# Modulation vectors of a diffusion trunk as float32 products in four 32-column strips

## The chip, the core and the metric

The kernel runs on one core of one Trainium2 chip. A core has five engines with their own instruction streams: TensorE (PE in the profile, its weight loads PEld), VectorE (DVE), ScalarE (ACT), GpSimd (POOL) and SyncE (SP), which here issues all transfers (DMA). The metric is the time of one execution in microseconds (us), the median of several runs; lower is better. TensorE has two clock levels, 1.2 and 2.4 GHz; the profile gives the granted clock as a share of the higher one.

## The reference

Two layers of a transformer-like trunk on 1,024 sample tokens and 128 context tokens (9 tiles of 128 rows), width 1,024, all in float32. Each layer is a mixer (attention and mLSTM, or RG-LRU and GLA) and a feed-forward part. Ahead of each of the four sub-layers the normalized input is scaled and shifted per column, and behind each the normalized output is multiplied by a gate. Those vectors are the *modulation*, and they are what the change is about:

```
mod = silu(c) @ ada_w[l] + ada_b[l]         # c: (2, 1024) sample and context; ada_w[l]: (1024, 6144)
shift, scale, gate = six parts of 1024      # three for the mixer, three for the feed-forward part
modulate(x) = rms_norm(x, g) * (1 + scale) + shift
residual    = x + gate * rms_norm(y, g)
```

So 2 layers x 6,144 columns are wanted, each a dot product over 1,024 rows for two right-hand sides. The matrices are 2 x 24 MB and are read once. The first thing needed is shift and scale of layer 0 (its columns 0 to 2,047); the other 10,240 columns are wanted only after the in-projection.

## The kernel before

Nothing is scheduled automatically: every engine has its program, in the order of the code, and semaphores order them. The stages that matter here, in order:

- **Constants**, then **norm stage** (`norm_sync`, `norm_tensor`, `norm_scalar`, `norm_vector`). SP loads four blocks of 512 columns of ada_w (`col_load`), the first group of in-projection weights (W0) and the first two token tiles. For the modulation, PE multiplies silu(c) as stationary operand (128 x 2) with 512 columns as moving operand, 8 products per block (`col_tensor`, L238); VectorE copies the 2 x 512 result (L254), PE turns it into columns (`col_turn`, L247), VectorE adds the bias (L260). Then for each of 9 tiles t: PE turns the normalized tile (`turn`, L428), VectorE modulates it (`modulate`, L501), ScalarE rounds it to the high part (`high`, L460) and computes the statistics of tile t+2 (`x_norm`, L340), VectorE normalizes tile t+2 (`norm`, L493) and then subtracts for the low part (`low`, L508), and PE multiplies high and low parts with group 0 (`unit`, 24 products, L439). The weights are split the same way: ScalarE makes the high part (`split_high`, L580), GpSimd the low part (`split_low`, L591). ScalarE's order is `split_high(0)`, `x_norm(0)`, `x_norm(1)`.
- **In-projection 0** (`proj_*`): PE does units of 24 products (L662, L665) for groups 1 to 5, 9 or 12 units each, ScalarE empties a bank (L717), SP stores it (L751, L753). Between units, at places given by FIRST_PRODUCT and PRODUCT_EVERY, lie 18 slots of modulation: for 512 columns each, VectorE scales and adds the 8 x 2 pieces of raw weights on its own (`ada_latent`, L296, L298) and PE sums over the partitions by 8 products with a column of ones (`ada_products`, L307). The small computations on the mLSTM gates (`gates_*`) are tied to the same slot numbers.
- **mLSTM stage**, then **attention stage**. The last 1,024 columns (a gate of layer 1) are done by `col_tensor` again: block 4 at the end of the mLSTM stage, block 5 between the first score products of the attention (`att_tensor`), where `col_turn`, `col_copy`, `col_keep` follow. An engine barrier (`next_stage`) lies between the two stages.

Of the kernel before, what the change touches and what calls it, by code (L numbers as in the profile page):

```python
# [13 lines left out]
ALU = mybir.AluOpType  # L14
# [4 lines left out]
P = 128  # L19
D = 1024  # L20
KD = D // P
# [52 lines left out]
def trunk(nc, A):  # L74
    st = ExitStack()
    with st:
# [59 lines left out]
        ada_raw = Region(SCR0, END)("ada_raw", [P, 2, 4096])  # L136

        ada_acc = Region(gate_row_at, AT0)("ada_acc", [P, 2, 2, 512])
# [10 lines left out]
        ada_in = [[early_of(f"ada_in{s}{h}") for h in range(2)] for s in range(2)]  # L149
        ada_first_in = [sem_of(f"ada_first_in{r}") for r in range(4)]  # L150
        ada_part = early_of("ada_part")
        ada_sum = [early_of(f"ada_sum{s}") for s in range(2)]
        ada_kept = [early_of(f"ada_kept{s}") for s in range(2)]
# [29 lines left out]
        def const_gpsimd(pool):  # L183
            nc.gpsimd.memset(ones[:, :], 1.0).then_inc(const_ready, 1)
            nc.gpsimd.memset(eps[:, :], EPS).then_inc(const_ready, 1)
            nc.gpsimd.memset(ident[:, :], 0.0).then_inc(const_ready, 1)
            pool.wait_ge(const_ready, 3)
            nc.gpsimd.affine_select(out=ident[:, :], in_=ident[:, :], compare_op=ALU.not_equal, fill=1.0,
                                    base=0, pattern=[[-1, P]], channel_multiplier=1).then_inc(const_ready, 1)
# [5 lines left out]
        def silu_vector(dve, chain):  # L195
# [3 lines left out]
            nc.vector.tensor_tensor(silu_c[:, :, :], silu_c[:, :, :], silu_t[:, :, :], ALU.mult).then_inc(silu_ready, 1)  # L199
# [5 lines left out]
        COLUMNS = [(0, 512 * n) for n in range(4)] + [(1, 5120), (1, 5632)]  # L205
        N_FIRST = 4
        col_first = Region(AT0, WT0)("col_first", [P, N_FIRST, KD, 512])
        col_later = Region(WT0, RAW0)("col_later", [P, 2, KD, 512])
        col_row = [Region(WT0 + (64 + 2 * s) * K, RAW0)(f"col_row{s}", [2, 512]) for s in range(2)]
        row_at = AT0 + 4 * KD * T - 4 * K  # L210
        col_row += [Region(row_at + 2 * K * s, row_at + 2 * K * (s + 1))(f"col_row_late{s}", [2, 512]) for s in range(2)]
        col_in = [early_of(f"col_in{s}") for s in range(2)]
        col_sum, col_copied, col_turned, col_kept = (early_of(n) for n in ("col_sum", "col_copied", "col_turned", "col_kept"))

        def col_raw(n):
            return col_first[:, n, :, :] if n < N_FIRST else col_later[:, 1 - n % 2, :, :]

        def col_line(n):
            return col_row[n % 2 if n < N_FIRST else 2 + n % 2]

        def col_bank(n):
            return 5 if n < N_FIRST else 6 + n % 2

        def col_load(sp, n):
            l, at = COLUMNS[n]
            arrived = ada_first_in[n] if n < N_FIRST else col_in[n % 2]
            sp.dma_start(col_raw(n), ada_v[l][:, :, at:at + 512]).then_inc(arrived, 16)

        def col_tensor(pe, n, part=range(KD)):
            if part[0] == 0:  # L230
                if n < N_FIRST:
                    pe.wait_ge(ada_first_in[n], 16)
                else:
                    pe.wait_ge(col_in[n % 2], 16)
                if n >= 2:
                    pe.wait_ge(col_copied, n - 1)
            for k in part:
                mm = nc.tensor.matmul(psum[0:2, 6 + n % 2, :], silu_c[:, k, :], col_raw(n)[:, k, :], start=(k == 0), stop=(k == KD - 1))  # L238
            if part[-1] == KD - 1:
                mm.then_inc(col_sum, 1)  # L240

        def col_turn(pe, n):
            pe.wait_ge(col_copied, n + 1)
            if n:
                pe.wait_ge(col_kept, n)
            for m in range(4):
                mm = nc.tensor.transpose(psum[:, col_bank(n), 8 * (n % 2) + 2 * m:8 * (n % 2) + 2 * m + 2], col_line(n)[:, m * P:(m + 1) * P], ident[0:2, 0:2])  # L247
            mm.then_inc(col_turned, 1)

        def col_copy(dve, n):  # L250
            dve.wait_ge(col_sum, n + 1)
            if n >= 2:
                dve.wait_ge(col_turned, n - 1)
            nc.vector.tensor_copy(col_line(n)[:, :], psum[0:2, 6 + n % 2, :]).then_inc(col_copied, 1)  # L254

        def col_keep(dve, n):
            l, at = COLUMNS[n]
            c = at // P
            dve.wait_ge(col_turned, n + 1)
            nc.vector.tensor_tensor(modc[:, l, c:c + 4, :], psum[:, col_bank(n), 8 * (n % 2):8 * (n % 2) + 8].rearrange("p (n s) -> p n s", s=2), ada_bias[:, l, c:c + 4, :], ALU.add).then_inc(col_kept, 1)  # L260
# [7 lines left out]

        SLOTS = 18
        def slot_source(q):
            l, at = (0, 2048 + 512 * q) if q < 8 else (1, 512 * (q - 8))
            return l, at

        def slot_raw(q):
            return ada_raw[:, q % 2, :]

        def ada_load(sp, q, h):
            l, at = slot_source(q)  # L280
            rows = slot_raw(q).rearrange("p (k n) -> p k n", k=KD)
            if q >= 2:
                sp.wait_ge(ada_part, 2 * KD * (q - 2) + KD * (h + 1))
            sp.dma_start(rows[:, 4 * h:4 * h + 4, :], ada_v[l][:, 4 * h:4 * h + 4, at:at + 512]).then_inc(ada_in[q % 2][h], 16)

        def ada_latent(dve, q):
            s, raw = q % 2, slot_raw(q)
            dve.wait_ge(ada_sum[s], q // 2)
            for k in range(KD):
                if k % 4 == 0:  # L290
                    dve.wait_ge(ada_in[s][k // 4], 16 * (q // 2 + 1))
                for who in range(2):
                    acc, w, c = ada_acc[:, s, who, :], raw[:, k * 512:(k + 1) * 512], silu_c[:, k, who:who + 1]
                    if k:
                        dve.wait_ge(ada_part, 2 * KD * q + 2 * k + who - 1)
                        nc.vector.scalar_tensor_tensor(acc, w, c, acc, ALU.mult, ALU.add).then_inc(ada_part, 1)  # L296
                    else:
                        nc.vector.tensor_scalar(acc, w, c, None, ALU.mult).then_inc(ada_part, 1)  # L298

        def ada_products(pe, q):  # L300
            s = q % 2
            pe.wait_ge(ada_kept[s], q // 2)
            pe.wait_ge(ada_part, 2 * KD * (q + 1))
            for who in range(2):
                for m in range(4):
                    at = 256 + 2 * m + who
                    mm = nc.tensor.matmul(psum[:, 6 + s, at:at + 1], ada_acc[:, s, who, m * P:(m + 1) * P], ones[:, 0:1], start=True, stop=True)  # L307
            mm.then_inc(ada_sum[s], 1)

        def ada_keep(dve, q):  # L310
# [3992 lines left out]
```

## Time and profile before

| | |
|---|---|
| median of 3 runs | 3076.02 us (3073.73 to 3084.77) |
| span of the profiled execution | 3072.7 us |
| its granted clock, mean | 0.979 |
| PE busy | 2905.5 us (95%) |
| DVE busy | 2025.2 us (66%) |

The profile is one execution of its own. Its span goes from the first to the last instruction; a run's time also holds what lies around it. The page gives no separate total for the profiled execution; the fastest run is 1.1 us above the span, the median 3.3 us.

### The profile page before, as it was taken

What the parts mean: (1) busy time and instruction counts of PE and PEld (TensorE: products, weight loads), DVE (VectorE), ACT (ScalarE), POOL (GpSimd) and SP (SyncE); (2) the same over time, 40 slices, a digit from 0 to 9 for tenths busy, and PEclk for the clock granted to TensorE, in tenths of its full rate; (3) what the DMA queues carried; (4) which work ended last, traced back from release to release, by engine and by line L of the source; (5) the groups of instructions that cost most, each with busy time, mean ns of one, the idle gap of its engine ahead of it and who ended that gap; (6) DMA issues with size and microseconds to landing.
All of it is one profiled execution on the core that took longest, in us unless ns stands there. A gap on an engine that the chain in (4) does not pass through costs nothing.

```text
span 3072.7 us, 41618 instructions
## 1 busy us (share of the span) xinstructions
PE 2905.5 (95%) x16227; PEld 2485.9 (81%) x16227; DVE 2025.2 (66%) x2480; ACT 1242.7 (40%) x2079; POOL 1426.1 (46%) x1004
## 2 busy tenths in 40 slices
PE   7999987999899999999998999989899999999998
PEld 3898876676689999978877888867789999978877
DVE  3679777544568444478886557669878444488886
ACT  2311155576653322233324377644553322233322
POOL 1121055567434444488870212157534544488870
PEclk9999989999999999999999999989999999999999
DMA  5566665100221332332251332342222223332241
GB/s 208 177 201 225 203 195 158 38 1 28 69 98 68 102 114 91 134 117 90 85 178 62 104 117 103 107 147 63 84 100 73 102 101 105 134 117 79 97 178 62
DMA packets 230881, 346.83 MB, mean 113 GB/s; under 512 B 32118, under 2 KB 124318, under 8 KB 230686
## 3 DMA queue, kind: packets, MB, share of 16 engines
q1 hardware_dynamic: 230686, 344.17, 33.5%
q8 instruction: 130, 2.13, 0.3%
q14 instruction: 65, 0.53, 0.1%
HBM read 259.18 MB, written 84.94 MB: 112 GB/s over the span
## 4 chain that ended last, share of the span: by engine, by line
PE 66%; POOL 11%; DVE 10%; issue 5%; ACT 5%; DMA 2%; SPq 1%; PEldq 0%; POOLq 0%; ACTq 0%; DVEq 0%; PEld 0%
PE psum L1002 19%; PE psum L1194 9%; PE psum L662 7%; POOL d_slot L1134 6%; PE psum L2966 5%; PE psum L1299 3%; PE psum L1647 3%; PE psum L665 3%; PE psum L1176 2%; PE psum L439 2%; PE psum L2609 1%; PE psum L829 1%; PE psum L2590 1%; PE psum L2591 1%; DVE ada_acc L296 1%
## 5 line engine op out<-in xcount | busy, mean ns | idle before, releaser
L1194 PE MATMUL psum<-d_slot 128*128 128x512 f32 x2016 | 468.2, 392 | 8.6 <-DVE yacc L1239 3.8
L1194 PEld LDWEIGHTS psum<-d_slot 128*128 128x128 f32 x2016 | 379.6, 189 | 93.0 <-DVE yacc L1239 5.4
L1002 PE MATMUL psum<-AT,w_slot 128*128 128x288 f32 x2688 | 369.1, 296 | 5.3 <-ACT u_s L1379 2.9
L1002 PEld LDWEIGHTS psum<-AT,w_slot 128*128 128x128 f32 x2688 | 362.5, 189 | 5.7 <-POOL w_slot L967 5.7
L1134 POOL TENSOR_TENSOR d_slot<-down_a,d_slot 128x512 fp32r<-128x512 f32 x168 | 300.6, 1814 | 71.8 <-ACT d_slot L1125 71.6
L591 POOL TENSOR_TENSOR WT<-RAW,WT 128x1024 fp32r<-128x1024 f32 (+3 forms) x30 | 111.5, 3740 | 427.7 <-ACT WT L580 427.7
L662 PE MATMUL psum<-WT,AT 128*128 128x512 f32 (+1 forms) x1296 | 282.5, 378 | 4.1 <-ACT stage L717 4.1
L1002 PE MATMUL psum<-s_hi,w_slot 128*128 128x288 f32 x1344 | 269.0, 295 | 3.3 <-issue 1.7
L662 PEld LDWEIGHTS psum<-WT,AT 128*128 128x128 f32 x1296 | 231.6, 190 | 46.9 <-ACT stage L717 4.3
L967 POOL TENSOR_TENSOR w_slot<-RAW,w_slot 128x512 fp32r<-128x512 f32 x112 | 155.8, 1402 | 224.2 <-ACT w_slot L963 224.2
L1002 PEld LDWEIGHTS psum<-s_hi,w_slot 128*128 128x128 f32 x1344 | 215.4, 188 | 4.1 <-issue 2.1
L2966 PE MATMUL psum<-WT,AT 128*128 128x512 f32 x864 | 206.3, 398 | 2.8 <-POOL WT L3148 2.5
L1460 DVE SCALAR_TENSOR_TENSOR hid<-hid 128x576 f32<-128x576 f32 x112 | 133.5, 1192 | 112.1 <-ACT hid L1379 109.2
L1002 PE MATMUL psum<-s_lo,w_slot 128*128 128x288 f32 x672 | 198.3, 295 | 0.0
L2966 PEld LDWEIGHTS psum<-WT,AT 128*128 128x128 f32 x864 | 164.0, 192 | 37.7 <-POOL WT L3148 2.7
L1125 ACT ACTIVATE d_slot<-down_a 128x1024 fp32r<-128x1024 f32 x84 | 89.0, 1059 | 253.6 <-PE psum L1194 140.4
L967 POOL TENSOR_TENSOR w_slot<-t,w_slot 128x512 fp32r<-128x512 f32 x84 | 128.1, 1526 | 122.2 <-ACT w_slot L963 122.2
L296 DVE SCALAR_TENSOR_TENSOR ada_acc<-ada_raw,silu_c,ada_acc 128x512 f32<-128x512 f32 x252 | 168.8, 742 | 16.3 <-DMA ada_raw<-ada_w 16.3
L665 PE MATMUL psum<-AT,WT 128*128 128x384 f32 (+1 forms) x936 | 171.8, 342 | 0.9 <-POOL WT L591 0.9
L717 ACT ACTIVATE stage<-psum 128x512 f32<-128x512 f32 (+3 forms) x93 | 49.3, 531 | 294.2 <-PE psum L662 194.3
L665 PEld LDWEIGHTS psum<-AT,WT 128*128 128x128 f32 (+1 forms) x936 | 160.0, 184 | 9.5 <-POOL WT L591 1.3
L2709 DVE TENSOR_REDUCE stats<-psum 128x1 f32<-128x1280 f32 x64 | 95.2, 1491 | 107.0 <-PE psum L2569 107.0
(481 smaller groups left out, 6057.9 us busy)
## 6 DMA issues: line engine op xcount, KB each, us to landing
RAW<-ffn_w SPq DMA_DIRECT2D x40, 1024.0 KB, 6.6
ada_raw<-ada_w SPq DMA_DIRECT2D x36, 1024.0 KB, 6.0
hidden<-hid SPq DMA_DIRECT2D x56, 576.0 KB, 2.8
down_a<-hidden SPq DMA_DIRECT2D x48, 512.0 KB, 6.1
RAW<-ffn_w SPq DMA_DIRECT2D x48, 512.0 KB, 7.1
RAW<-w_in_even SPq DMA_DIRECT2D x5, 2048.0 KB, 8.2
RAW<-w_in_odd SPq DMA_DIRECT2D x5, 2048.0 KB, 8.0
mix_x<-x_all SPq DMA_DIRECT2D x18, 512.0 KB, 3.3
```

The source lines that it names most:

```text
L296: nc.vector.scalar_tensor_tensor(acc, w, c, acc, ALU.mult, ALU.add).then_inc(ada_part, 1)
L591: ins = nc.gpsimd.tensor_tensor(WT[:, g % 2, 1, sl], RAW[:, sl], WTf[:, g % 2, 0, sl], ALU.subtract)
L662: mm = nc.tensor.matmul(psum[:, s, 0:width], AT[:, a, k, rows_], wt(g, b, width)[:, k, :], start=first, stop=last)
L665: mm = nc.tensor.matmul(psum[0:feats, s, 0:TB], wt(g, a, width)[:, k, cols_], AT[:, b, k, s * TB:(s + 1) * TB], start=first, stop=last)
L967: nc.gpsimd.tensor_tensor(w_slot[p][:, 1, :, :], w_source(p, g), w_slot[p][:].bitcast(F32)[:, 0, :, :], ALU.subtract).then_inc(f_low, 1)
L1002: mm = nc.tensor.matmul(psum[:, bank + b, 0:HB], w_slot[p][:, w, k, :], TOKENS[p][x][:, k, b * HB:(b + 1) * HB], start=(begins and k == 0 ...
L1134: ins = nc.gpsimd.tensor_tensor(d_slot[n % 3][:, part, 1, k, :], src[:, k, :], d_slot_f[n % 3][:, part, 0, k, :], ALU.subtract)
L1194: mm = nc.tensor.matmul(psum[:, D_RING[q % 3] + pair % 2, :], slot[:, 0, x, k, pair * P:(pair + 1) * P], slot[:, 1, w, k, :], start=(k == ...
L1299: mm = nc.tensor.matmul(psum[:, DOWN_BANK[n % 8], :], H1[:, 1 - g % 2, a, m, (u // 2) * P:(u // 2 + 1) * P], w2[b][:, m, (u % 2) * 512:(u ...
L1460: nc.vector.scalar_tensor_tensor(h, h, 0.0, h, ALU.max, ALU.mult).then_inc(h_ready, 1)
L2709: nc.vector.tensor_reduce(neg_max[:, n % 2, u:u + 1], psum[:, b:b + 3, :].rearrange("p b n -> p (b n)")[:, 0:KEYS], AX.X, ALU.max, negate= ...
L2966: mm = nc.tensor.matmul(psum[:, 2 * s + h, :], AT[:, a, k, t * P:(t + 1) * P], wt(8 * l + N_GROUPS + h, b, 512)[:, k, :], start=(k == 0 an ...
```

## The change

All 12,288 columns are now float32 products on PE, in six pieces of 2,048 columns, and each piece in four pairs of row blocks (`mod_load`, 2 MB each). silu(c) is padded with zeros from 2 to 32 columns (`silu_w`), and for each row block four products of 512 columns are issued whose results go to partitions 0-31, 32-63, 64-95 and 96-127 of one bank (`mod_tensor`). One copy (128 x 512), four full 128 x 128 turns and one addition finish a piece. The first piece is computed ahead of the first tile, the other five in 20 slots between the units of in-projection 0; the blocks behind it in the mLSTM and attention stages are gone, and so is VectorE's part. In the norm stage the token tiles are loaded first, `turn(0)` stands behind the second of four pairs, and `low(t)` comes ahead of `norm(t + 2)`. The gate computations are tied to slots three further on.

```diff
-        def ada_latent(dve, q):
...
-            for k in range(KD):
...
-                        nc.vector.scalar_tensor_tensor(acc, w, c, acc, ALU.mult, ALU.add).then_inc(ada_part, 1)
...
+        SUPERS = 6
+        PAIRS = KD // 2
+        STRIPS = 4
+        MOD_BANK, MOD_TURN_BANK = 4, 5
...
+        def mod_load(sp, i):
+            l, at = super_at(i // PAIRS)
+            q = i % PAIRS
+            if i >= PAIRS + 2:
+                sp.wait_ge(mod_used, i - 1)
+            sp.dma_start(mod_raw(i), ada_v[l][:, 2 * q:2 * q + 2, at:at + 2048]).then_inc(mod_arrived(i)[0], 16)
+
+        def mod_tensor(pe, i):
+            n, q = i // PAIRS, i % PAIRS
+            pe.wait_ge(*mod_arrived(i))
+            if q == 0 and n:
+                pe.wait_ge(mod_row, n)
+            for k in range(2):
+                for j in range(STRIPS):
+                    mm = nc.tensor.matmul(psum[32 * j:32 * j + 32, MOD_BANK, :], silu_w[:, 2 * q + k, :], mod_raw(i)[:, k, 512 * j:512 * j + 512],
+                                          start=(q == 0 and k == 0), stop=(q == PAIRS - 1 and k == 1))
+            mm.then_inc(mod_used, 1)
+
+        def mod_turn(pe, n):
...
+                mm = nc.tensor.transpose(psum[:, MOD_TURN_BANK, m * P:(m + 1) * P], mod_line[:, m * P:(m + 1) * P], ident[:, :])
...
+            nc.vector.tensor_copy(mod_line[:, :], psum[:, MOD_BANK, :]).then_inc(mod_row, 1)
...
-            col_load(sp, 0)
-            col_load(sp, 1)
-            load_group(sp, 0)
-            col_load(sp, 2)
             x_load(0)
             x_load(1)
-            col_load(sp, 3)
+            mod_load(sp, 0)
+            mod_load(sp, 1)
+            load_group(sp, 0)
+            mod_load(sp, 2)
+            mod_load(sp, 3)
...
-            turn(0)
+            for i in range(PAIRS):
+                mod_tensor(pe, i)
+                if i == 1:
+                    turn(0)
+            mod_turn(pe, 0)
...
                 modulate(t)
+                low(t)
                 if t + 2 < TILES:
                     norm(t + 2)
-                low(t)
...
-        FIRST_LOAD, FIRST_PRODUCT, PRODUCT_EVERY = 2150, 2850, 1180
+        LATER = PAIRS * (SUPERS - 1)
+        FIRST_PRODUCT, PRODUCT_EVERY = 1500, 1040
+        GATES_BEHIND = 3
...
-                        ada_products(pe, q)
-                        gates_tensor(pe, q)
+                        mod_tensor(pe, PAIRS + q)
+                        if q and q % PAIRS == 0:
+                            mod_turn(pe, q // PAIRS)
+                        gates_tensor(pe, q - GATES_BEHIND)
...
-            pe.wait_ge(num_kept, 2 * TILES)
-            col_tensor(pe, N_FIRST)
...
-                if u % 2:
-                    col_tensor(pe, N_FIRST + 1, range(2 * u - 2, 2 * u + 2))
```

The first place is the program of PE at the start of the norm stage. Before (col_first is raw ada_w, mix_n a normalized tile, WT and AT the split operands of a unit):

```order
L238 MATMUL psum<-col_first,silu_c 2x512 x16
L247 MATMUL psum<-ident,col_row_71 128x2 x4
L238 MATMUL psum<-col_first,silu_c 2x512 x8
L247 MATMUL psum<-ident,col_row_72 128x2 x4
L238 MATMUL psum<-col_first,silu_c 2x512 x8
L247 MATMUL psum<-ident,col_row_71 128x2 x4
L247 MATMUL psum<-ident,col_row_72 128x2 x4
L428 MATMUL psum<-ident,mix_n_77 128x128 x8
L428 MATMUL psum<-ident,mix_n_78 128x128 x8
L439 MATMUL psum<-WT,AT 128x512 x24
```

And of the change, the same place:

```order
L239 MATMUL psum<-mod_first,silu_w 32x512 x16
L375 MATMUL psum<-ident,mix_n_73 128x128 x8
L239 MATMUL psum<-mod_first,silu_w 32x512 x16
L248 MATMUL psum<-ident,mod_line 128x128 x4
L375 MATMUL psum<-ident,mix_n_74 128x128 x8
L386 MATMUL psum<-WT,AT 128x512 x24
```

The number of products stays 32; the turn of tile 0 now stands ahead of the second half of them instead of behind all.

The second place is PE in in-projection 0, from its first modulation product on. Before:

```order
L662 MATMUL psum<-WT,AT 128x272 x216
L665 MATMUL psum<-AT,WT 128x384 x24
L307 MATMUL psum<-ones,ada_acc 128x1 x8
L665 MATMUL psum<-AT,WT 128x384 x72
L307 MATMUL psum<-ones,ada_acc 128x1 x8
L665 MATMUL psum<-AT,WT 128x384 x48
L307 MATMUL psum<-ones,ada_acc 128x1 x8
```

And of the change:

```order
L603 MATMUL psum<-WT,AT 128x272 x120
L239 MATMUL psum<-ada_raw,silu_w 32x512 x8
L603 MATMUL psum<-WT,AT 128x272 x96
L239 MATMUL psum<-ada_raw,silu_w 32x512 x8
L606 MATMUL psum<-AT,WT 128x384 x72
L239 MATMUL psum<-ada_raw,silu_w 32x512 x8
L606 MATMUL psum<-AT,WT 128x384 x48
L239 MATMUL psum<-ada_raw,silu_w 32x512 x8
L606 MATMUL psum<-AT,WT 128x384 x72
L239 MATMUL psum<-ada_raw,silu_w 32x512 x8
L248 MATMUL psum<-ident,mod_line 128x128 x4
```

Each slot still has 8 products, of 512 columns instead of one, and there are 20 slots for 18; the first now lies inside the first group of units.

The third place is VectorE in the norm loop; of the change:

```order
L452 TENSOR_SCALAR mix_v<-psum,pre_scale,modc 128x128 x8
L459 TENSOR_TENSOR AT<-mix_v,AT 128x8x128
L444 TENSOR_SCALAR mix_n_73<-mix_x_71,stats 128x1024
L452 TENSOR_SCALAR mix_v<-psum,pre_scale,modc 128x128 x8
L459 TENSOR_TENSOR AT<-mix_v,AT 128x8x128
```

Before, the rows of the second and third kind stood the other way round.

## Rows read from the trace of the kernel before

**Rows 1.** The page: busy time, share of the span and instructions of each engine.

```profile
PE 2905.5 (95%) x16227; PEld 2485.9 (81%) x16227; DVE 2025.2 (66%) x2480; ACT 1242.7 (40%) x2079; POOL 1426.1 (46%) x1004
```

**Rows 2.** Windows: stretch, length, busy of each engine, clock, DMA share, GB/s.

```profile
150.00:388.00 238.00, 234.96 (x1243) 208.09 (x1241) 189.54 (x312) 37.44 (x56) 29.33 (x3) 0.99 0.62 209
```

**Rows 3.** Timeline, norm stage's start: start us, us, engine, instruction, idle before.

```profile
12.89 16.05 PE L238 MATMUL psum<-col_first,silu_c 128*2 128x512 f32 x32 [12.89 <-DMA col_first<-ada_w]
...
23.62 3.62 ACT L580 ACTIVATE WT<-RAW 128x4096 fp32r<-128x4096 f32 x1 [17.51 <-DMA RAW<-w_in_even]
...
27.39 8.83 POOL L591 TENSOR_TENSOR WT<-RAW,WT 128x4096 fp32r<-128x4096 f32 x1 [25.69 <-ACT WT L580]
...
32.06 4.71 DVE L493 TENSOR_SCALAR mix_n<-mix_x,stats 128x1024 f32<-128x1024 f32 x1 [2.33 <-ACT stats L342]
...
36.98 7.03 PE L238 MATMUL psum<-col_first,silu_c 128*2 128x512 f32 x16 [0.41 <-DMA col_first<-ada_w]
...
46.46 2.64 DVE L501 TENSOR_SCALAR mix_v<-psum,pre_scale,modc 128x128 f32<-128x128 f32 x8 [0.72 <-PE psum L428]
...
49.24 1.94 PE L428 MATMUL psum<-ident,mix_n 128*128 128x128 f32 x8 [2.90 <-DVE mix_v L501]
...
53.86 7.78 PE L439 MATMUL psum<-WT,AT 128*128 128x512 f32 x24 [2.67 <-DVE AT L508]
```

**Rows 4.** Timeline, the norm loop: one period, and its end.

```profile
77.27 5.71 PE L439 MATMUL psum<-WT,AT 128*128 128x512 f32 x24 [0.74 <-issue]
...
79.94 1.06 ACT L460 ACTIVATE AT<-mix_v 128x1024 fp32r<-128x1024 f32 x1 [3.65 <-DVE mix_v L501]
...
82.64 0.75 DVE L493 TENSOR_SCALAR mix_n<-mix_x,stats 128x1024 f32<-128x1024 f32 x1 [2.73 <-ACT stats L342]
82.81 1.03 PE L428 MATMUL psum<-ident,mix_n 128*128 128x128 f32 x8
...
83.31 1.22 DVE L508 TENSOR_TENSOR AT<-mix_v,AT 128x1024 fp32r<-128x1024 f32 x1
...
84.63 5.69 PE L439 MATMUL psum<-WT,AT 128*128 128x512 f32 x24 [0.78 <-issue]
...
103.13 3.17 DVE L508 TENSOR_TENSOR AT<-mix_v,AT 128x1024 fp32r<-128x1024 f32 x1 [1.13 <-ACT AT L460]
...
117.40 18.32 PE L662 MATMUL psum<-WT,AT 128*128 128x272 f32 x144
```

**Rows 5.** In-projection 0: group of L307, PE's waits, and one slot in the chain.

```profile
L307 PE MATMUL psum<-ones,ada_acc 128*128 128x1 f32 x288 | 33.3, 245 | 2.6 <-DVE ada_acc L296 2.6
...
PE psum L662 <- ACT stage L717: 4.1, 1, 4.1
...
PE psum L307 <- DVE ada_acc L296: 2.6, 2, 2.3
...
197.70 1.68 PE psum L307 x16
```

**Rows 6.** Timeline of the GLA stage: products on half the array's rows, and their weight loads.

```profile
2045.09 0.71 PE L3998 MATMUL psum<-gl_kqk 64*128 64x128 f32 x8
...
2045.08 0.52 PEld L3998 LDWEIGHTS psum<-gl_kqk 64*128 64x128 f32 x8 [0.42 <-issue]
```

**Rows 7.** Timeline from the end of the mLSTM stage into the attention.

```profile
527.73 0.33 SPq L2190 DMA_DIRECT2D new_C<-C_n  x1
...
530.25 8.22 PE L238 MATMUL psum<-col_later,silu_c 128*2 128x512 f32 x16
...
538.70 1.42 PE L2569 MATMUL psum<-kS,qS 128*128 128x512 f32 x6 [0.23 <-PEq L163]
539.57 2.89 DVE L2709 TENSOR_REDUCE stats<-psum 128x1 f32<-128x1280 f32 x2 [11.87 <-PE psum L2569]
...
549.26 0.69 DVE L2716 CAST m_q<-psum 64x512 fp32r<-64x512 f32 x1
...
550.91 0.60 ACT L2660 ACTIVATE prob<-psum 128x512 f32<-128x512 f32 x1 [10.18 <-PE psum L2591]
```

More of the change, by code:

```diff
@@ L221, in col_bank @@
[L221 to L240, printed above, removed]
@@ L413, in norm_tensor @@
             pe.wait_ge(silu_ready, 1)
-            for n in range(N_FIRST):
-                col_tensor(pe, n)
-                if n:
-                    col_turn(pe, n - 1)
-            col_turn(pe, N_FIRST - 1)
             def turn(t):
@@ L508, in low @@
                 nc.vector.tensor_tensor(AT[:, 1, :, t * P:(t + 1) * P], B.v[:, :, :], ATf[:, 0, :, t * P:(t + 1) * P], ALU.subtract).then_inc(at_low[s], 1)
-            for n in range(N_FIRST):
-                col_copy(dve, n)
-                if n:
-                    col_keep(dve, n - 1)
-                if n in (1, 2):
-                    norm(n - 1)
-            col_keep(dve, N_FIRST - 1)
-            dve.wait_ge(col_kept, N_FIRST)
+            norm(0)
+            norm(1)
+            mod_copy(dve, 0)
+            mod_keep(dve, 0)
+            dve.wait_ge(mod_kept, 1)
             pre_scales(dve, chain, 0, 0)
@@ L635, in products_at @@
             if (c, u) == (N_GROUPS - 1, units(c) - 1):
[L636 to L637 removed]
+                t1 = FIRST_PRODUCT + PRODUCT_EVERY * LATER
+            return [q for q in range(LATER) if t0 <= FIRST_PRODUCT + PRODUCT_EVERY * q < t1]
         def products_before(c, u):
@@ L643, in products_before @@
             return products_at(c - 1, units(c - 1) - 1) if c > 1 else []
-        def loads_at(c, u):
-            t0 = sum(unit_cost(cc) * units(cc) for cc in range(1, c)) + unit_cost(c) * u
-            t1 = t0 + unit_cost(c)
-            loads = [(FIRST_LOAD + PRODUCT_EVERY * (q - 2) + PRODUCT_EVERY // 2 * h, q, h) for q in range(2, SLOTS) for h in range(2)]
-            if (c, u) == (N_GROUPS - 1, units(c) - 1):
-                t1 = FIRST_LOAD + PRODUCT_EVERY * SLOTS
-            return [(q, h) for t, q, h in sorted(loads) if t0 <= t < t1]
         def proj_unit(pe, l, c, i, s):
@@ L690, in proj_vector @@
                 return
-            for q in range(SLOTS):
-                ada_latent(dve, q)
-                if q:
-                    ada_keep(dve, q - 1)
-                gates_vector(dve, chain, q)
-            ada_keep(dve, SLOTS - 1)
-            for s in range(2):
-                dve.wait_ge(ada_kept[s], SLOTS // 2)
+            for q in range(LATER):
+                if q and q % PAIRS == 0:
+                    mod_copy(dve, q // PAIRS)
+                    mod_keep(dve, q // PAIRS)
+                gates_vector(dve, chain, q - GATES_BEHIND)
+            mod_copy(dve, SUPERS - 1)
+            mod_keep(dve, SUPERS - 1)
+            dve.wait_ge(mod_kept, SUPERS)
             gate_ends(dve, chain)
@@ L739, in proj_sync @@
                     sp.wait_ge(at_low[s], (5, 4)[s])
-                for q, h in ((0, 0), (0, 1), (1, 0), (1, 1)):
-                    ada_load(sp, q, h)
+                for q in range(2):
+                    mod_load(sp, PAIRS + q)
             for c in range(1, N_GROUPS):
@@ L2181, in mlqk_sync @@
                 qk_load(sp, v)
-            for n in range(N_FIRST, N_FIRST + 2):
-                sp.wait_ge(u_sum, nth(1, CTX - 1 + n - N_FIRST) + 1)
-                col_load(sp, n)
             sp.wait_ge(qk_const_in, 16 * N_QK_CONST)
@@ L2627, in att_tensor @@
                     turned_scores(n, kt)
-                    if s == 0:
-                        for later in range(N_FIRST, N_FIRST + 2):
-                            col_turn(pe, later)
                     if n < 2 * CTX - 1:
@@ L2727, in att_vector @@
                 biggest(0, u)
-            for later in range(N_FIRST, N_FIRST + 2):
-                col_copy(dve, later)
             keep_maxima(0)
-            for later in range(N_FIRST, N_FIRST + 2):
-                col_keep(dve, later)
-            dve.wait_ge(col_kept, N_FIRST + 2)
-            post_scales(dve, chain, 1, 1)
             for n in range(1, BATCHES):
```

122 lines of the change are left out of this document (39 added, 83 removed).

## The prediction

> **What bounds the kernel now.** I read the page's busy shares first: PE is busy 95% of the span [rows 1], so whatever PE does or waits for decides, and VectorE's 66% matters only where PE waits for it. Then I cut the span into stretches and looked at in-projection 0: in 238 us PE is busy 234.96, VectorE 189.54, the transfers 62% [rows 2]. So the 18 slots of `ada_latent` load VectorE heavily, but they hardly cost time. PE's waits say it directly: from 100 to 400 us it waits 2.6 us in all for VectorE's sums [rows 5]. What the slots do cost is their own PE time, 1.68 us each [rows 5]. Third, the timeline at the three places where the change touches a chain that is not full of PE work: the start [rows 3], the norm loop [rows 4], and the seam between mLSTM and attention [rows 7]. All later stages keep their order and are left alone.
>
> **The unknown price: four strips.** No row has products in column strips, so I bound it. A float32 product of 512 columns stands in the trace as two records, and 16 of them take 7.03 us [rows 3]: 0.44 a record, 0.88 a product. Four strips one after another cost 3.5 us, four at once 0.88. The nearest row is the GLA stage's, where products use 64 of the 128 rows, alternating halves: 8 records of 128 columns take 0.71 us [rows 6]. One after the other they would take 8 x 0.11 plus the tail of the last (8 full-array turns of the same width: 1.03 [rows 4]). So disjoint parts of the array do work at the same time, in float32 too; at once it is. I take 0.88 for four strips, 1.76 for a slot (two row blocks). A second cost shows in the same place: the weight loads of that group stand still 0.42 us first [rows 6], where the record ahead of them, of 256 columns, would explain half of 0.44; some 0.2 us is the price of changing between full and split array. Two changes per slot: 0.4. A slot is then **2.1 us**, bounds 1.7 (no price for changing) and 7.4 (strips in series).
>
> The Trainium skill (TensorE: Matmul & The Clock Gate, Part 3) reports 2.38 times for three column strips of 512 columns, not three; by an estimate from that share four strips would take 1.1 us instead of 0.88, a slot 2.6 instead of 2.1, and the sum below would come out some 10 us higher. No run here shows it yet. The Trainium skill (TensorEngine Tiling (Array Packing), Key Properties) says that a change of tiling mode drains TensorE; the 0.42 us gap agrees.
>
> **Part by part.**
>
> *Start of the norm stage.* Before, the last block arrives at 36.98, its 8 products take 7.03, and modulate(0) starts at 46.46 [rows 3]. Arrivals are a plain queue: W0 lands at 23.62 as the third of 2 MB transfers, the last block at 36.98 with 5 MB more ahead of or in it, so 2.7 us per MB. Now 5 MB lie ahead of W0 and not 4, so it lands near 26.2; the last pair near 37.0 as before. With strips only 3.5 us of products remain behind it, which alone would win 5. But turn(0) now stands ahead of the second half of the products, and it needs norm(0). ScalarE splits W0 first (3.62), to 29.8; GpSimd's low part runs 8.8 from there, to 38.7. In the trace norm(0) starts at 32.06 and takes 4.71 instead of 0.75, ending half a us behind GpSimd's 36.22 [rows 3, 4]: VectorE is held while GpSimd works. So norm(0) ends near 39.3. PE has been idle by then since about 24 (the second pair lands near 21, and its products take 1.8 to 3.5), so I take its clock to be at the lower level, as behind the pause ahead of 49.24, where 8 turns took 1.94 instead of 1.03 [rows 3, 4]: 8 turns 1.9, then changing over and four sets of strips, half of them at twice the price, 4.8 → 46.1; copy 0.7, change and 4 turns 0.8, addition and scale 0.5: modulate(0) at **48.2, 1.7 later** than before. Bounds: 41 (norm not held) and 51 (low clock throughout).
>
> *Norm loop.* Before, unit(0) starts 7.4 behind modulate(0), since low(0) stands behind norm(2), which waits for ScalarE. With low first: modulate 2.64, high 1.06, low 1.22 and handovers, 5.0. So unit(0) starts at 53.2 against 53.86 [rows 3]. Each period before is 7.36 (77.27 to 84.63): modulate, high, 1.7 of statistics, norm, low [rows 4]. With low ahead, low ends 5.0 into the period and no longer waits, while PE needs a unit and 8 turns, 5.6 + 1.05 = 6.65; the loop becomes PE's. That is 0.65 won in some five periods. One is lost again: GpSimd's low part of group 1 holds low(7) as it did before (3.17 instead of 1.22 [rows 4]), and now PE waits right behind it, 1.0. The stage ends **3.2 earlier** than 117.40; late next is PE itself. Bounds: 0 and 6.
>
> *In-projection 0.* Removed from PE: 18 x 1.68 and 2.6 of waits [rows 5], 32.8. Added: 20 slots x 2.1 = 42.4. One of them is free: it lies ahead of the 4.1 us in which PE waits for a full bank [rows 5], which is set by a store behind the next weights' load and doesn't move with it. So 40.3, and 5 times four turns at 0.5 (half of 1.03 [rows 4]), 2.5. VectorE's copy between (0.7) has two units to itself, and nothing is queued ahead of it there: free. The loads are 40 MB instead of 36, at 62% of the queues: hidden, as long as SP isn't held up. Net **10 later**; with series strips 110, with no price for changing 2.
>
> *Seam and attention.* `col_tensor(4)` occupies PE from 530.25 to the barrier at 538.5 [rows 7]. Without it two things are late next, both near 531: the store of C (issued 527.73, half a MB at 2.7 a MB and its latency, no longer behind a 2 MB load) and ScalarE's copy of what PE finished at 530.25: **7.3 earlier**. Behind the barrier, VectorE's four maxima take 4 x 1.45 from 539.57 [rows 7], to 545.4, if PE's 8 products of block 5 aren't between; the maxima's copy starts at 549.26 and would start at about 546.2, **3.1 earlier**, and the two small turns behind it are covered by then. The first exponential moves by the same 10 (GpSimd's preparation comes to be due at nearly the same moment, so not by more). Bounds 7 and 11.5. Together 10.4.
>
> *Sum:* −3.2 + 10 − 10.4 = −3.6 on the profiled span of 3072.7, so 3069.1; the median shown lies 3.3 above the span, so **3072 us**. The change takes most of VectorE's 189.54 us away from a place where hardly anyone waits, and pays with PE.
>
> **Rivals.**
>
> *A, the forecast:* strips at once, 2.1 a slot. 3072, own range 3062 to 3084.
>
> *B, strips overlap only by halves.* Each float32 product is two records on the same cells. If products start strictly in order, the second record of a strip waits for its first, the next strip starts only with it, and four strips take 4 x 0.44 = 1.76. The GLA row doesn't exclude that: with two tiles both orders give the same 0.71. Then 19 slots cost 0.88 x 2 = 1.8 more, 33, and the start 3.5: 3109.
>
> *C, strips in series:* slots 7.4, 101 more in the in-projection (4.1 of one stay hidden), start 10: 3183. For it speaks only that no row shows column strips; against it the half-array row.
>
> *D, clearly faster.* The start: if norm(0) isn't held (x loads now come first), the four sets of strips end at 41, 7 earlier; and if changing the array's division costs nothing, 8 less. Either alone stays within 0.5%; both give 3057. Against the first speak both held VectorE rows [rows 3, 4]; against the second the 0.42 gap. It decides once both terms are nearly fully won.
>
> **Numbers.** Chances: A 0.63, B 0.18, C 0.12, D 0.07. A measurement of this kernel can tell about 0.5%, 15.4 us, from no change: 3060.6 to 3091.4. Of A, 0.52 lies within, 0.07 below and 0.04 above (stalls for late loads behind SP's slow gather for the gates, low clock at the start). So faster 0.14, same 0.52, slower 0.34. The range reaches from 3059 to B's 3112 and leaves out C, most of D and a little of A.
>
> **What would show it.** In the profile after: a slot of L239 in the in-projection, start to the next unit: 2.1 (A), 3.9 (B), 7.4 (C). norm(0) ends half a us behind GpSimd's low part, near 39. The loop's period 6.7 with PE without waits, in-projection starting near 114 and its barrier near 396. First product behind the mLSTM barrier 7 us less after the in-projection's end. What would make it wrong: strips not at once, first of all; then PE waiting for L239's loads, which SP issues only after a slot is used and behind the gates' gather.

## The result, and the profile after

| | before | after |
|---|---|---|
| median | 3074.92 us (3073.73 to 3084.77, 4 runs) | 3060.75 us (3059.44 to 3064.97, 4 runs) |
| span of the profiled execution | 3072.7 us | 3057.7 us |
| its granted clock, mean | 0.979 | 0.978 |

The ratio after to before is 0.9948, with a 95% interval of 0.9929 to 0.9967. In a second comparison (experiment 11: six runs of the change, 17 of the kernel before) it was 0.9957 (0.9942 to 0.9973), 3063.39 against 3076.54 us. So the change makes the kernel about 13 to 14 us faster. I had forecast 4. The range (3059 to 3112) held the time, near its lower end.

The page after, its first part; it answers to [rows 1]:

```profile
PE 2875.0 (94%) x16227; PEld 2450.8 (80%) x16227; DVE 1826.6 (60%) x2174; ACT 1242.6 (41%) x2079; POOL 1423.4 (47%) x1005
```

VectorE lost 199 us of work and the kernel gained 15: where it worked, hardly anyone waited. The windows after (length, then busy time of PE, PEld, VectorE, ScalarE, GpSimd, then clock, DMA share, GB/s); the last row answers to [rows 2]:

```profile
0.00:118.00 118.00, 79.56 (x409) 59.45 (x410) 52.79 (x96) 41.24 (x62) 17.77 (x19) 0.91 0.52 190
118.00:150.00 32.00, 30.00 (x226) 26.61 (x226) 0.00 (x0) 6.81 (x10) 9.54 (x2) 1.00 0.82 300
150.00:388.00 238.00, 235.59 (x1233) 176.54 (x1232) 12.86 (x53) 33.05 (x53) 25.04 (x15) 1.00 0.59 213
```

In this stretch of the in-projection VectorE falls from 189.54 to 12.86 us, PE stays full, and the clock is 1.00 where it was 0.99.

The timeline of the norm stage after (start us, us, engine, instruction, idle before); it answers to [rows 3, 4]:

```profile
16.08 3.64 PE L239 MATMUL psum<-mod_first,silu_w 128*32 128x512 f32 x16 [16.08 <-DMA mod_first<-ada_w]
...
31.66 8.47 DVE L444 TENSOR_SCALAR mix_n<-mix_x,stats 128x1024 f32<-128x1024 f32 x2 [26.92 <-ACT stats L297]
...
39.52 1.97 PE L375 MATMUL psum<-ident,mix_n 128*128 128x128 f32 x8 [15.09 <-DVE mix_n L444]
...
41.42 5.18 PE L239 MATMUL psum<-mod_first,silu_w 128*32 128x512 f32 x32
...
48.56 2.64 DVE L452 TENSOR_SCALAR mix_v<-psum,pre_scale,modc 128x128 f32<-128x128 f32 x8
...
53.70 6.25 PE L386 MATMUL psum<-WT,AT 128*128 128x512 f32 x24 [0.45 <-DVE AT L459]
...
60.58 5.73 PE L386 MATMUL psum<-WT,AT 128*128 128x512 f32 x24
...
66.94 5.71 PE L386 MATMUL psum<-WT,AT 128*128 128x512 f32 x24
...
96.40 3.88 DVE L459 TENSOR_TENSOR AT<-mix_v,AT 128x1024 fp32r<-128x1024 f32 x1 [1.13 <-ACT AT L411]
...
100.38 11.16 PE L386 MATMUL psum<-WT,AT 128*128 128x512 f32 x48 [1.46 <-issue]
...
111.38 15.29 PE L603 MATMUL psum<-WT,AT 128*128 128x272 f32 x120
```

The rows at 60.58 and 66.94 have no wait in brackets any more: a period is 6.36 us and all PE's. norm(0) and norm(1) on VectorE take 8.47 us together, while GpSimd makes the low part of W0; PE's turn waits for the first.

In-projection 0 after, timeline of PE, from its first slot on:

```profile
126.60 1.93 PE L239 MATMUL psum<-ada_raw,silu_w 128*32 128x512 f32 x16
128.46 3.29 PE L603 MATMUL psum<-WT,AT 128*128 128x272 f32 x24
133.75 9.34 PE L603 MATMUL psum<-WT,AT 128*128 128x272 f32 x72 [2.00 <-ACT stage L662]
143.02 1.92 PE L239 MATMUL psum<-ada_raw,silu_w 128*32 128x512 f32 x16
144.87 12.75 PE L606 MATMUL psum<-AT,WT 128*128 128x384 f32 x72
...
182.47 1.92 PE L239 MATMUL psum<-ada_raw,silu_w 128*32 128x512 f32 x16
184.33 0.66 PE L248 MATMUL psum<-ident,mod_line 128*128 128x128 f32 x4
184.74 8.60 PE L606 MATMUL psum<-AT,WT 128*128 128x384 f32 x48
...
230.35 1.92 PE L239 MATMUL psum<-ada_raw,silu_w 128*32 128x512 f32 x16 [0.47 <-DMA ada_raw<-ada_w]
```

A slot, from its start to the next unit's, is 143.02 to 144.87, 1.85 us; four turns are 184.33 to 184.74, 0.41. The seam after; it answers to [rows 7]:

```profile
522.57 0.33 SPq L2132 DMA_DIRECT2D new_C<-C_n  x1
...
522.86 2.98 PE L2188 MATMUL psum<-ident,qk_hl 128*128 128x128 f32 x12 [3.28 <-POOL qk_hl L2323]
...
526.62 1.43 PE L2509 MATMUL psum<-kS,qS 128*128 128x512 f32 x6 [0.78 <-ACTq L162]
...
534.62 0.69 DVE L2648 CAST m_q<-psum 64x512 fp32r<-64x512 f32 x1 [1.21 <-PE psum L2515]
...
536.46 0.63 PE L2530 MATMUL psum<-qS,kS 128*128 128x512 f32 x1
...
536.75 0.60 ACT L2593 ACTIVATE prob<-psum 128x512 f32<-128x512 f32 x1 [8.00 <-PE psum L2531]
```

From the last store of the mLSTM stage to the first score product there were 11.0 us, now 4.1. The two profiled executions are cut at the same places: the norm stage ends where PE starts the first product of the in-projection, the in-projection where PE starts the first product of the mLSTM stage (389.28 before, 385.01 after), and the mLSTM stage at the first score product of the attention. "Low clock" is how long the granted clock stood at its lower level (1.2 GHz) inside the in-projection.

| | norm stage ends | in-projection (low clock) | mLSTM stage | attention to first exponential | all behind it | span |
|---|---|---|---|---|---|---|
| before | 117.40 | 271.88 (10.2) | 149.42 | 12.21 | 2521.75 | 3072.7 |
| after | 111.38 | 273.63 (0) | 141.61 | 10.13 | 2520.98 | 3057.7 |
| difference | −6.0 | +1.75 | −7.8 | −2.1 | −0.8 | −15.0 |
| forecast | −3.2 | +10.0 | −7.3 | −3.1 | 0 | −3.6 |

Every sign was right. The difference between 4 and 15 us is 8 in the in-projection and 3 in the norm stage. One profile is one execution, and the stages differ by some us from one to the next: in the profiles of the experiments the work behind the first exponential, which none of their edits touches, took 2519.1 to 2527.7 us, and the mLSTM stage 147.4 to 149.4 with the old seam and 139.3 to 143.0 with the new one. All experiments below are read with the same cuts. Where nothing else is said they are edits of the changed kernel.

### The profile page after: what moved, and what is told of

Same layout as the page of the kernel before. It is cut to its first block, busy times and chain, and to the rows that moved or that the text cites. A ratio compares the mean times of both kernels' runs of the same rounds, so it can differ in the third digit from the quotient of the medians.

```text
span 3057.7 us, 41239 instructions
## 1 busy us (share of the span) xinstructions
PE 2875.0 (94%) x16227; PEld 2450.8 (80%) x16227; DVE 1826.6 (60%) x2174; ACT 1242.6 (41%) x2079; POOL 1423.4 (47%) x1005
## 4 chain that ended last, share of the span: by engine, by line
PE 67%; POOL 13%; DVE 9%; ACT 5%; issue 5%; DMA 2%; SPq 0%; POOLq 0%; ACTq 0%; DVEq 0%
PE psum L948 19%; PE psum L1140 9%; PE psum L603 7%; POOL d_slot L1080 6%; PE psum L2892 5%; PE psum L606 4%; PE psum L1245 3%; PE psum L1593 3%; PE psum L1122 2%; PE psum L386 1%; PE psum L2548 1%; PE psum L239 1%; POOL WT L539 1%; PE psum L775 1%; PE psum L2530 1%
## 5 line engine op out<-in xcount | busy, mean ns | idle before, releaser
L2703 POOL TENSOR_TENSOR p_low<-prob,p_high 128x512 fp32r<-128x512 f32 x96 | 122.5, 1285 | 84.2 <-ACT p_high L2596 84.1
```

The source lines that it names most:

```text
L2703: nc.gpsimd.tensor_tensor(p_low[:, j % 2, :], prob[:, s % 3, :], p_high[:].bitcast(F32)[:, j % 2, :], ALU.subtract).then_inc(low_done, 1)
```

## The experiments

**1. Do the four strips work at once?** All products of a slot go to the same 32 columns of the array; the bank is cleared once. Three quarters of the modulation are then missing from their places, and only the time is read.

```diff
-  mm = nc.tensor.matmul(psum[32 * j:32 * j + 32, MOD_BANK, :], ...
+  mm = nc.tensor.matmul(psum[0:32, MOD_BANK, :], ...
```

> All four products of a row block write to partitions 0 to 31, so they cannot use different columns of the array; everything else stays. The other three strips of the bank are cleared once, so the modulation is wrong for three quarters of the columns: the time only is read. Theory (the strips of the changed kernel run at once, 1.86 us a slot): in series the eight products take 7.0 us, a slot 7.0 to 7.2, the in-projection about 100 us longer, the start 10 later, 3170 in all. Rival (the products are cheap for another reason, such as the narrow stationary operand): a slot stays near 1.9 and the time near 3060.

Measured: 3178.07 us (before, in the same comparison, 3078.79; one run each). Timeline of this kernel, PE:

```profile
137.43 7.05 PE L240 MATMUL psum<-ada_raw,silu_w 128*32 128x512 f32 x16
144.42 12.37 PE L604 MATMUL psum<-WT,AT 128*128 128x272 f32 x96
```

The slot is 6.99 us instead of 1.85, the in-projection 373.16 instead of 273.63, 99.5 more. Number and size of the products are the same; only their place in the array differs. Strips at once are what makes the change affordable, and four of them take the time of one: a slot has two row blocks, and 1.85 is 2 x 0.88 and a remainder of 0.1.

**2. Does the order of issue matter?** The two row blocks of a strip one behind the other, instead of the four strips.

```diff
-            for k in range(2):
-                for j in range(STRIPS):
+            for j in range(STRIPS):
+                for k in range(2):
```

> Within a slot the two products of one strip now stand next to each other, and then comes the next strip. Theory A (each strip has a queue of its own, a product starts as soon as its own columns are free): still two products deep, a slot stays at 1.86. Theory B (products start strictly in program order, and the four strips overlap only because neighbours differ): the second product of a strip waits for the first and the next strip starts with it, five steps of 0.43 to 0.88: a slot takes 3.5 to 4.4, the in-projection 33 to 50 us longer.

Measured: 3065.69 us (one run); timeline of PE:

```profile
127.24 1.94 PE L239 MATMUL psum<-ada_raw,silu_w 128*32 128x512 f32 x16
129.12 3.29 PE L603 MATMUL psum<-WT,AT 128*128 128x272 f32 x24
134.26 10.86 PE L603 MATMUL psum<-WT,AT 128*128 128x272 f32 x72 [1.86 <-ACT stage L662]
```

A slot is 1.88 instead of 1.85. A strip's products do not hold up those of the next strip that stand behind them in the program. Rival B rested on just that and falls. The last row shows something else: the 72 products behind the wait for a bank take 10.86 us here and took 9.34 in the changed kernel. The records have the clock at the lower level for 3.4 us there. The same wait was not followed by it in the profiled run of the changed kernel.

**3. What is the modulation part worth without the swap of low and norm?**

```diff
                 modulate(t)
-                low(t)
                 if t + 2 < TILES:
                     norm(t + 2)
+                low(t)
```

> The changed kernel with the old order of VectorE in the norm loop (norm of tile t+2 ahead of the low parts of tile t). Theory: the period goes back from 6.36 to 7.36 and unit(0) starts about 2.3 later, so that the stage ends 8 later than with the change. Rival (the shorter period came from the clock or from other load times): the period stays under 6.7. The in-projection behind it should take the same time as in the changed kernel.

Measured: 3070.46 us (one run). The norm stage ends at 119.36, 8.0 later than with the swap. Its timeline:

```profile
77.10 0.75 DVE L444 TENSOR_SCALAR mix_n<-mix_x,stats 128x1024 f32<-128x1024 f32 x1 [2.73 <-ACT stats L297]
...
77.77 1.22 DVE L459 TENSOR_TENSOR AT<-mix_v,AT 128x1024 fp32r<-128x1024 f32 x1
...
79.09 5.73 PE L386 MATMUL psum<-WT,AT 128*128 128x512 f32 x24 [0.74 <-issue]
...
86.58 5.69 PE L386 MATMUL psum<-WT,AT 128*128 128x512 f32 x24 [0.89 <-issue]
```

The wait of 2.73 us for ScalarE's statistics stands ahead of the low part again, and the period is back at 7.4 to 7.5 us (79.09 to 86.58). The in-projection takes 273.79 us, as in the changed kernel. To its first exponential this kernel needs 544.5 us, 6.4 less than before (550.9): 10.3 are won in the mLSTM stage and the attention, and 3.9 lost ahead of them.

**4. What did VectorE's sums cost the kernel before?** An edit of the kernel before: VectorE sums up one of eight row blocks and leaves out seven, and the counts that the waits on `ada_part` ask for are lowered to match (not shown).

```diff
-                for who in range(2):
+                for who in range(2 if k == 0 else 0):
```

> The kernel before with only the first of eight row blocks scaled by VectorE in each slot, so the modulation of those columns is wrong; PE's products, the loads and their order stay. Theory: PE's two waits for VectorE (2.6 us) go, and with them the two low stretches of the clock behind them, 1.7 us each; the in-projection gets 5.5 to 6.5 shorter and has one low stretch left, behind the wait for a bank. Rival (the low stretches come by themselves, as they do at times elsewhere): 2.6 shorter and still three low stretches.

Measured: 3068.49 us (one run). PE's waits in the in-projection of this kernel (us in all, times, the longest):

```profile
PE psum L662 <- ACT stage L717: 4.0, 1, 4.0
PE psum L2200 <- DVEq L163: 1.7, 1, 1.7
```

The line with `ada_acc` of [rows 5], 2.6 us, is gone, but the in-projection is 6.4 us shorter (265.47). The low clock in it fell from 10.2 to 4.2 us. Two timeline rows of the kernel before, one directly behind each of its two waits for sums, show the rest:

```profile
183.36 14.34 PE L665 MATMUL psum<-AT,WT 128*128 128x384 f32 x72
...
296.51 12.79 PE L662 MATMUL psum<-WT,AT 128*128 128x512 f32 x48
```

At full clock 72 such products take 12.75 and 48 take 11.16 (144.87 and 100.38 in the timelines after). So each wait was followed by a stretch at the lower clock that cost another 1.6 us. 2.6 and twice 1.6 are 5.8 of the 6.4; in this kernel PE also reaches the two rows behind the waits 2.5 and 0.5 us sooner, by the distance of starts, and not only the 2.3 and 0.3 that the waits show. The third stretch stands behind the 4.1 us for the bank: 10.85 us for 72 products that take 9.34, 1.5 more. I had priced waits by their own length only.

**5. Is the start bound by norm(0)?** ScalarE computes the statistics of the first two tiles ahead of the first weight split, so that norm(0) is done before GpSimd works.

```diff
-            split_high(act, 0)
             x_norm(0)
             x_norm(1)
+            split_high(act, 0)
```

> The changed kernel with one move on ScalarE: the statistics of tiles 0 and 1 stand ahead of the split of the first weights. The token tiles land near 10, so norm(0) ends near 13, before GpSimd starts, and turn(0) no longer waits for it. Theory (the hold of VectorE by GpSimd's low part costs the start its gain): the last pair lands at 37, its eight products end at 41, modulate(0) starts near 43 instead of 48.6 and the stage ends 4 to 5.5 earlier, 3056 in all. Rival 1: the low clock takes it back, since PE is idle longer: unit(0) takes 10 instead of 6.3 and the stage ends only 1 to 2 earlier. Rival 2: unit(0) now waits for the low part of the weights near 39: no effect, since it starts later than that.

Measured: **3054.31 us** (3049.49 to 3058.79), ratio to before 0.9929 (0.9913 to 0.9945). Timeline of this kernel:

```profile
9.53 0.75 DVE L444 TENSOR_SCALAR mix_n<-mix_x,stats 128x1024 f32<-128x1024 f32 x1 [5.09 <-ACT stats L297]
...
23.38 1.09 PE L375 MATMUL psum<-ident,mix_n 128*128 128x128 f32 x8
...
35.39 1.92 PE L239 MATMUL psum<-mod_first,silu_w 128*32 128x512 f32 x16 [1.66 <-DMA mod_first<-ada_w]
...
39.26 2.64 DVE L452 TENSOR_SCALAR mix_v<-psum,pre_scale,modc 128x128 f32<-128x128 f32 x8
```

norm(0) takes 0.75 us instead of being held, PE's last set waits for its transfer and for nothing else, and modulate(0) starts 9.3 earlier. I had expected it near 43, from a last transfer at 37 and four us of products behind it; the transfer is there at 35.39 and its products take 1.92. The norm stage ends at 102.72, 8.7 earlier than in the changed kernel.

**6. The swap alone.** The kernel before with `low(t)` ahead of `norm(t + 2)` and nothing else, first in one run and then timed (experiment 10).

> The kernel before with only the new order of VectorE in the norm loop. Theory: the period falls from 7.36 to 6.36 and unit(0) starts about 2.3 earlier, the stage ends 6 to 8 earlier than before, at 109 to 111; the in-projection takes its 271.9 as before. Rival: the stage needs the earlier start of the changed kernel too, and ends less than 4 earlier.

Measured: 3062.57 us in that run. The norm stage ends at 110.04, 7.4 earlier than before and 1.3 earlier than with the whole change, whose start is later; its period is 6.36. From this one run it looked as if the swap were the whole gain.

**7. Does a fully clocked seam help?** Products that nobody reads (`unread(n)` issues n of them, 192 columns each), 10 ahead of the turns at the end of the mLSTM stage and 4 behind them.

```diff
+            unread(10)
             for part in range(3):
                 turn_qk(CTX, part)
+            unread(4)
```

> The changed kernel with 14 products nobody reads at the end of the mLSTM stage: ten ahead of the last turns, where PE waits 3.3 us for GpSimd, and four behind them. Theory (without col_tensor, PE is so little busy at the seam that its clock falls, and the last turns and first score products run at half speed): the granted clock between 520 and 540 rises, the 12 turns take 1.9 instead of 3.0, the way from the barrier to the first exponential loses 0.5 to 1.5, 1 to 2.5 us in all. Rival: the low clock there comes from the pause behind the barrier, and nothing moves by more than 0.3.

Measured: 3062.19 us (3060.87 to 3068.7), ratio 0.9953 (0.9937 to 0.997): no difference from the change (0.9948). Windows of this kernel, over the turns and the first products of the attention:

```profile
527.00:532.00 5.00, 3.74 (x22) 2.77 (x20) 1.28 (x1) 3.76 (x13) 0.00 (x0) 1.00 0.46 146
532.00:537.00 5.00, 2.24 (x9) 1.51 (x10) 4.41 (x4) 0.00 (x0) 2.10 (x5) 0.82 1.04 394
537.00:542.00 5.00, 4.12 (x12) 2.87 (x10) 1.09 (x2) 1.57 (x3) 4.16 (x8) 0.50 0.41 144
```

The turns run at full clock (1.00), as wanted, and take 1.9 us instead of 3.0. But the mLSTM stage isn't shorter for it (142.56, changed kernel 141.61). Behind the barrier PE waits for VectorE's maxima (it is busy 2.24 of 5 us), the clock falls to its lower level, 0.50, and from the first score product to the first exponential it takes 9.90 us instead of 10.13. The gain that my theory promised isn't there. Of the rival the half behind the barrier held, where the clock falls anyway while PE waits; it was wrong on the turns, which the unread products did speed up.

**8. The second slot one unit behind the first,** so that two slots lie ahead of the wait for a bank.

```diff
-   ... if t0 <= FIRST_PRODUCT + PRODUCT_EVERY * q < t1]
+   ... if t0 <= (FIRST_PRODUCT + 304 if q == 1 else FIRST_PRODUCT + PRODUCT_EVERY * q) < t1]
```

> The changed kernel with its second slot one unit behind the first, so that both lie ahead of the wait for a bank. Theory: the remaining wait of 2.0 falls to 0.1 to 0.3, and the in-projection gets 1.7 to 1.9 shorter. Rival: the loads of the third and fourth pair are issued earlier and push the stores of the features back in the queue, the wait grows by as much as the slot took, and nothing is won.

Measured: 3063.88 us (one run). Timeline of PE:

```profile
130.13 3.29 PE L603 MATMUL psum<-WT,AT 128*128 128x272 f32 x24
133.35 1.92 PE L239 MATMUL psum<-ada_raw,silu_w 128*32 128x512 f32 x16
135.32 9.35 PE L603 MATMUL psum<-WT,AT 128*128 128x272 f32 x72
```

The wait is gone, no stretch of low clock lies in the in-projection, and it lasts 271.50, 2.1 less (one run). So the 4.1 us in which PE waited for a bank before [rows 5] can hide two slots; the change hides one.

**9 to 11. A version out of 5 and 8, and the swap and the change once more,** together, with more runs.

> Both edits together: tile statistics ahead of the first weight split on ScalarE, and the second modulation slot one unit behind the first. Theory (the norm stage is bound at its start by norm(0), the in-projection's bank wait is a place where one slot is hidden, and the two don't touch each other): norm stage ends near 102.7 (8.7 earlier than in the changed kernel), in-projection lasts near 272.8 (2.1 less than the 274.9 of the kernel with the norms ahead), attention and the rest as before it; span 3048, time about 3050 to 3052, ratio to the kernel before 0.992. Rival (the shift of the stage's start moves the weight stores against the loads so that the bank wait comes back elsewhere): in-projection 274.9, ratio 0.993, no difference from the kernel with the norms ahead alone.

> The kernel before with only the low parts ahead of the next norm, no part of the modulation changed; its one look gave 3062.57. Theory (this swap carries nearly the whole gain of the change, the strips about nothing): ratio to the kernel before 0.995 to 0.997 and no difference from the changed kernel that its interval can tell. Rival (the swap gives only the 3.2 of the norm loop that I forecast, and the rest came from the strips): ratio 0.999, clearly above the changed kernel's.

> The changed kernel once more, on the same chip as the two others, so that the three are compared with the same runs of the kernel before. Theory: ratio 0.9948 as measured (0.993 to 0.997), within 0.1% of the kernel with the low parts first alone. Rival (the strips carry most of the gain): at least 0.2% below it.

| | median (us) | ratio to before (95%) | norm stage ends | in-projection (low clock) |
|---|---|---|---|---|
| before (17 runs) | 3076.54 | | | |
| swap alone (10), 12 runs | 3068.35 | 0.9974 (0.9965 to 0.9983) | 110.04 | 275.99 (17.1) |
| the change (11), 6 runs | 3063.39 | 0.9957 (0.9942 to 0.9973) | 110.87 | 275.12 (3.4) |
| 5 and 8 together (9), 5 runs | 3051.79 | 0.9921 (0.9906 to 0.9935) | 105.42 | 271.64 (0) |

The swap gives 8.2 us; what I concluded from one run of it in experiment 6 was wrong. The rest of the change gives 5.0 more. The two intervals overlap a little, so that split is likely and not beyond doubt. Two things speak for it: four of the six runs of the change are faster than the fastest of the twelve runs of the swap (3064.99), and the seam, which the swap doesn't touch, is shorter in every kernel with the strips. Experiment 3, the change without the swap, was 8.3 faster than before, but that is one run each. Version 9 is the fastest of all, 24.8 us faster than before. It isn't told apart from experiment 5 by its time; its in-projection is 3.3 us shorter, of which 1.5 is a low stretch that experiment 5 had behind its wait for a bank; the other 1.8 stand for the 2.1 of the second hidden slot. Its norm stage ended 2.7 later; 1.7 of that is the last set of first products, which ran at the lower clock in its profiled run, and 0.8 is their transfer, which came that much later. Timeline of version 9, where experiment 5 has 35.39 with 1.92:

```profile
36.16 3.63 PE L239 MATMUL psum<-mod_first,silu_w 128*32 128x512 f32 x16 [1.34 <-DMA mod_first<-ada_w]
```

Experiments 6 and 10 are the same program, and their profiled runs took 3062.57 and 3073.64 us. Their in-projections lasted 271.68 and 275.99, and the clock was low for 10.2 and 17.1 us in them; another 5.1 of the difference lies behind the first exponential (2519.1 and 2524.2). Behind the wait of 2.3 us for a sum both have such a row, at half speed where the kernel before took 1.92; this is experiment 10's:

```profile
174.19 3.51 PE L307 MATMUL psum<-ones,ada_acc 128*128 128x1 f32 x16 [2.31 <-DVE ada_acc L296]
```

What differs is the next wait, 0.3 us: the 48 products behind it took 11.21 us in experiment 6 (290.45) and 14.05 in experiment 10 (290.96). So the length of these stretches differs from run to run, and part of the difference of 8 us in the in-projection is luck of the two profiled executions.

## Why the prediction was right or wrong

**Strips at once, forecast A: right.** A slot was put at 2.1 us, from 0.88 a product and 0.4 for changing the array's division. It is 1.85 to the next unit, and the unit behind it takes up to 0.16 longer than behind an old slot (48 products from start to start 11.15, before 10.99): 2.0. In series it is 7.0 (experiment 1), where I wrote 7.4. The half-array row of the GLA stage [rows 6] was the right neighbour. By the share that the Trainium skill gives for three strips (TensorE: Matmul & The Clock Gate, Part 3) I had estimated 2.6; these runs show less, the four strips as good as fully at once, so the measurement decides. Rival B fell with experiment 2, rival C with experiment 1.

**In-projection +10: the step that failed.** "Removed from PE: 18 x 1.68 and 2.6 of waits" left out what a wait does to the clock behind it, and the slot was put too high. Line by line at full clock: 20 slots 40.0, five times four turns 2.1 (I took 2.5), a wait for a transfer 0.5 (I had none), less 18 x 1.70, less 2.6, less 2.1 of the bank's wait: +7.3. That is 2.7 under the forecast, and 2.4 of it is the slot, 2.0 for 2.1 twenty times. The larger part is the clock. The three slow rows behind waits in the kernel before (10.85, 14.34 and 12.79 us for 9.34, 12.75 and 11.16) were 4.7 us, and the changed kernel had none of them in its profiled execution: +2.6, measured +1.75. Of the 0.9 between, 0.3 is what the two waits for sums delayed PE beyond their own length (experiment 4), and 2.0 is the upper end for a slot; the rest is not accounted for. The slow rows were there to be read in the trace of before, and its clock of 0.99 in [rows 2] pointed to them. Experiment 4 confirms it from the other side: taking away 2.6 us of waits gave 6.4. The other profiles agree: the bank's wait of 3.9 to 4.1 us was followed by a slow group in all four of its profiles (before, 4, 6, 10), the one of 1.9 to 2.0 in four of six (2, 5, 7, 11; not in the changed kernel's first profile nor in 3), the one of 2.3 in all three; and where the bank's wait was gone or 0.3 us long (1, 8, 9) there was no such stretch. What stays open is how much of it a typical run gains, since experiment 11 had one such stretch (275.12), like experiments 2, 5 and 7.

**Norm loop: right in kind, too small.** I wrote a period of 6.65 from "5.6 + 1.05"; it is 6.36. Unit and turns are busy for 5.73 and 1.03 us, and 0.4 of these 6.76 lies over the start of the next group; I had added two busy times instead of taking the distance of two starts. modulate(0) was forecast at 48.2 and starts at 48.56, unit(0) at 53.2 and 53.70; norm(0) was held by GpSimd as forecast, and the 1.0 that I put back at low(7) is there, a wait of 1.46. Five periods gave 5.3 and not 3.3, since those before took up to 7.68 us (62.27 to 69.95) and mostly 7.36. What I had not priced is the stretch of low clock at the start: unit(0) takes 6.25 us for 7.78 before. That is 1.5. Together −6.0 for −3.2, the end of the bounds that I gave, 0 and 6. norm(0) and norm(1) took 8.47 us beside GpSimd's work and 0.75 each in experiment 5, without it; the Trainium skill (SBUF — State Buffer, SBUF: two separate sides) says that the port pair these two engines share is locked for a whole instruction, and the trace agrees.

**Seam −7.3: right.** The mLSTM stage is 7.8 shorter, and from the store of C to the first score product it is 6.9. **Attention −3.1: right in kind, it is −2.1.** The maxima come without PE's products between, and the maxima's copy starts 8.0 us behind the first score product instead of 10.6, 2.6 less. But PE's own work behind it runs at the lower clock now: 0.63 us for a score product that took 0.47 and 0.40. Before, the products of block 5 kept PE busy in this gap; now it waits. Experiment 7, with the clock kept up ahead of the barrier, was no faster.

**The whole.** By the medians the change gives 14.2 and 13.2 us in the two comparisons, for 4 forecast. The difference to the forecast in the profiled pair is 11.4: 8.3 is the in-projection, more than half of it clock; 2.8 is the norm stage; the other terms cancel to 0.3. I gave 0.52 to no measurable change and 0.14 to a gain above 0.5%; the two comparisons say 0.52% and 0.43%, at the bound between the two, and both intervals exclude no change.

## What to carry to other kernels

A wait of PE costs more than its own length when the clock falls behind it, so look at the rows directly behind each wait, and compare their durations with the same group elsewhere. For a loop that becomes PE's, take the distance of two starts, not the sum of two busy times. When a change has several parts, time the smallest one by itself with enough runs: here one run of the one-line swap credited it with everything, twelve with 8 of 13 us, and moving one line behind two others (experiment 5), found by asking what PE waits for at the start, gave another 6 to 9 by the ratios.

## What the runs showed of the hardware

- Four 32-column strips of float32 products with 512 columns take 0.9 us, the time of one product; one behind the other 3.5 (half of the slots of 1.85 and 6.99 us). The order in which strips are issued changes a slot by 0.03 us.
- Behind most waits of 2 to 4 us in the otherwise full in-projection, and behind two of three waits of 0.3 us for a sum, PE's clock stood at the lower level for 3.4 or 6.8 us. 3.4 us made the work behind 1.5 to 1.6 us longer; 6.8 us cost about 3 (experiment 10: 14.05 for 11.16, and 3.51 for 1.92 with 14.34 for 12.75 behind it). The same wait in the same program was followed by stretches of different length, or by none, in different runs.
